# A hybrid decoder step: a reordered projection loop, and a recurrence by dependent products in place of transition matrices

### What does this kernel compute?

```
p, z  = columns of (h @ w_in)                       # h: 520 tokens x 1024
xs    = p + (shifted p - p) * mu                    # r, wl, k, v, al
decay = exp(-exp(w0-dependent(tanh(wl) @ w_decay2)))
a     = sigmoid(a0 + al @ w_a2)
kk    = k * k_k, scaled to norm 1 per head ;  k = k * (1 + (a-1) * k_a)
step:  Sk = S kk
       S  = S * decay - Sk (kk * a)^T + v k^T       # 16 heads, S is 64x64
       o  = S r
o      = groupnorm(o) * gn_g + gn_b + sum(r*k*r_k) * v ;  o *= silu(z)
y      = x + gate * ((sig(g_a) * (o_a @ w_pa) + sig(g_b) * (o_b @ w_pb)) @ w_out)
```

### Which lines change?

In the loop the low-rank product of the decay for the next pair moves into the iteration before, between the transposes of the values and the gram A; the one of the rate stays behind the gram KB0. The key norms move from behind the transposes to right behind the value projection. The queries (kk) are no longer transposed; they are stored as they are. The gram A now has its own record. In the chain the transition matrices go: for each chunk the state is multiplied by the queries, the stored part is added on VectorE, and the sum is multiplied by (keys times inverse); a decayed state and the stored values' part are added. Heads go in two groups of four pairs. GpSimd forms the decayed state plus stored part for each chunk. The first two chunk pairs are loaded during attention, into tiles that attention has done with.

```
@@ -517,31 +512,37 @@
                 last = mm(bank[h][:, 0:HT], M.c("ones"), lsq[:, r_, F[h]], start=(r_ == 0), stop=(r_ == 1))
...
-        def lora(i):
+        def lora_tiles(i, n):
+            rows = halves[n]
+            for h in range(2):
+                for cols in halves:
+                    last = mm(bank[2 * n + h][cols, 0:FS[h].stop - FS[h].start], wlo[rows, i * P + cols.start:i * P + cols.stop], la[rows, FS[h]], start=True, stop=True)
+            return last
+
+        def decay_lora(i):
             if i == 0:
                 pe.wait_ge(la_ok, 1)
                 pe.wait_ge(wlo_in, 32)
                 pe.wait_ge(kva_rt, 1)
             else:
                 pe.wait_ge(v_sb, 2 * i)
+            lora_tiles(i, 0).then_inc(lw_mm, 1)
+
+        def gate_lora(i):
+            if i > 0:
                 pe.wait_ge(r_sb, i)
...
-            for h in range(2):
...
-            last.then_inc(lora_mm, 1)
+            lora_tiles(i, 1).then_inc(lora_mm, 1)
...
@@ -587,33 +588,29 @@
...
-                mm(a[halves[1], 2 * P:3 * P], zD[:, 0, NC, :], M.c("ident"), start=True, stop=True)
                 last = by_heads(mm, b[:, 2 * P:2 * P + NR], M.c("ones")[:, 0:RH], rkp[:, :])
-            elif job == "VZ":
+            elif job == "V":
                 for m in range(4):
-                    nc.tensor.transpose(a[:, m * P:(m + 1) * P], tV[:, m * P:(m + 1) * P], M.c("ident"))
-                for m in range(4):
-                    last = nc.tensor.transpose(b[:, m * P:(m + 1) * P], zD[:, 0, 2 * m:2 * m + 2, :].rearrange("p c t -> p (c t)"), M.c("ident"))
+                    last = nc.tensor.transpose(a[:, m * P:(m + 1) * P], tV[:, m * P:(m + 1) * P], M.c("ident"))
...
@@ -629,32 +626,31 @@
...
+        decay_lora(0)
         for i in range(NP + 1):
             g, more = i - 1, i < NP
-            if more:
-                lora(i)
             grams(g, "KB0")
             if more:
+                gate_lora(i)
                 keys(i)
             if i == 0:
                 query_latent(0)
             grams(g, "KB1")
             if more:
                 values(i)
-            grams(g, "S", "VZ")
-            if more:
                 norms(i)
             if i == 0:
                 query_latent(1)
+            grams(g, "S", "V")
+            if i + 1 < NP:
+                decay_lora(i + 1)
+            if i == NP:
+                pe.wait_ge(v_sb, 2 * NP)
+                wide_tiles(pe, nc, M, N_ZA, hT[:, :, W0:T], bank[1:3], range(2))
             grams(g, "A")
             if more:
                 receptance(i)
             grams(g, "W")
-            if i == NP - 1:
-
-                pe.wait_ge(v_sb, 2 * NP)
-                pe.wait_ge(r_sb, NP)
-        wide_tiles(pe, nc, M, N_ZA, hT[:, :, W0:T], bank[1:3], range(2))
 
...
 
...
+        cumulate(0)
         for i in range(NP + 1):
             g, more = i - 1, i < NP
-            if more:
-                cumulate(i)
             grams(g, "KB0")
+            if g >= 0:
+                mix_values(g)
             if more:
                 mix_keys(i)
             grams(g, "KB1")
             if more:
                 unscaled(i)
+                key_max(i)
             grams(g, "S")
             if more:
                 written_keys(i)
-                mix_values(i)
-            grams(g, "VZ")
+                factors(i)
+            if i + 1 < NP:
+                cumulate(i + 1)
             if more:
-                key_max(i)
-                factors(i)
                 mix_receptance(i)
             grams(g, "W")
...
+        def decayed(c):
+
+            of = s_of(c)
+            for g, n in enumerate(four):
+                if c == NC:
+                    pool.wait_ge(first, 64)
+                    pool.wait_ge(br_mm, 2)
+                else:
+                    pool.wait_ge(st_ok, st_count(c - 1, g))
+                q.tensor_tensor(DSW[:, n], of[:, n], bc(M.dec[:, n, place(c)], C, 2), ALU.mult)
+                if c < NC:
+                    pool.wait_ge(w_in[buf(c)], 16 * loads(c))
+                pool.drain()
+                q.tensor_tensor(DSW[:, n], DSW[:, n], w8[:, n] if c == NC else wk[buf(c)][:, c % 2, n], ALU.add).then_inc(d_ok, 1)
+
+        for c in steps:
+            if c != 0:
+                decayed(c)
 
...
+        def pair_by_keys(k, part):
+
+            pe.wait_ge(bd_in[k % 2], 16 * (k // 2 + 1))
+            if k > 0:
+                pe.wait_ge(g_ok, k + 1)
+            for p in range(NP)[four[part]]:
+                for h in range(2):
+                    for e in range(2):
+                        last = by_keys(bank[e], 2 * k + e, bd[k % 2], h ^ e, p)
+            if part == 1:
+                last.then_inc(g_mm, 1)
+
+        def corrected(c):
+
+            n = z8 if c == NC else zk[buf(c)][:, place(c) % 2]
+            if c == NC:
+                pe.wait_ge(first, 64)
+            else:
+                pe.wait_ge(z_in[buf(c)], 16 * loads(c))
+            for g in range(2):
+                if c != NC:
+                    pe.wait_ge(st_ok, st_count(c - 1, g))
+                for p in range(NP)[four[g]]:
+                    for h, rows in enumerate(halves):
+                        last = mm(bank[2 + g][rows, p % 4 * C:(p % 4 + 1) * C], n[rows, p, :], s_of(c)[rows, p, :], start=True, stop=True)
+                last.then_inc(x_mm, 1)
+
+        def state(c):
+
+            pe.wait_ge(g_ok, 1 if c == NC else c // 2 + 2)
+            keys = G[3] if c == NC else G[2 * buf(c) + c % 2]
+            for g in range(2):
+                if c == 0:
+                    pe.wait_ge(ak_in[0], 16)
+                    pe.wait_ge(st_ok, st_count(NC, g))
+                else:
+                    pe.wait_ge(x_ok, x_count(c, g))
+                if c == NC:
+                    pe.wait_ge(br_ok, 2)
+                for p in range(NP)[four[g]]:
+                    for h, rows in enumerate(halves):
+                        last = mm(bank[4 + g][rows, p % 4 * C:(p % 4 + 1) * C], keys[rows, p, :], x_of(c)[rows, p, :], start=True, stop=True)
+                last.then_inc(st_mm, 1)
+
...
+        def outputs(e):
+
+            c = NC - 1 + e
+            pe.wait_ge(ro_in, 64)
+            pe.wait_ge(br_ok, 2)
+            pe.wait_ge(x_ok, x_count(c, 1))
...
-                    for rows, banks in parts:
...
+                for start, w, of in ((True, rq[e], s_of(c)), (False, BR[e], x_of(c))):
+                    for rows in halves:
+                        last = mm(bank[7 - e][rows, p * C:(p + 1) * C], w[rows, p, :], of[rows, p, :], start=start, stop=not start)
...
-        inverses_by_keys(M.x1, ((halves[1], NC), (halves[0], NC - 1)), 0)
-        pe.wait_ge(g_ok, 1)
-        pe.wait_ge(e_in[0], 16)
-        transitions(0, M.x1, [even]).then_inc(mr_mm, 1)
-        inverses_by_keys(M.x2, ((halves[1], NC),), 1)
-        pe.wait_ge(g_ok, 2)
-        transitions(0, M.x2, [(halves[1], bank[4:6])]).then_inc(ro_mm, 1)
-        pe.wait_ge(bd_in[0], 16)
-        inverses_by_keys(bd[0], ((halves[1], 0), (halves[0], 1)), 2)
-        pe.wait_ge(ident, 3)
+        for p in range(NP):
+            for h in range(2):
+                by_keys(bank[7], NC, M.x1, h, p)
+                last = by_keys(bank[6], NC - 1, M.x1, 1 - h, p)
+        last.then_inc(br_mm, 1)
+        for p in range(NP):
+            for h in range(2):
+                last = by_keys(bank[5], NC, M.x2, h, p)
+        last.then_inc(br_mm, 1)
+        pair_by_keys(0, 0)
+        pair_by_keys(0, 1)
+        corrected(NC)
         state(NC)
+        state(0)
         outputs(1)
-        for k in range(4):
-            pe.wait_ge(g_ok, k + 3)
-            pe.wait_ge(e_in[(k + 1) % 2], 16 * ((k + 1) // 2 + 1))
-            if k == 0:
-                pe.wait_ge(ro_ok, 2)
-                pe.wait_ge(mr_ok, 2)
-            else:
-                pe.wait_ge(mr_ok, 2 * (2 * k + 1))
-            transitions(k + 1, bd[k % 2], [even, odd]).then_inc(mr_mm, 1)
-            if k < 3:
-                pe.wait_ge(bd_in[(k + 1) % 2], 16 * ((k + 1) // 2 + 1))
-                inverses_by_keys(bd[(k + 1) % 2], ((halves[1], 2 * k + 2), (halves[0], 2 * k + 3)), k + 3)
-            state(2 * k)
-            if k == 3:
-                pe.wait_ge(mr_ok, 2 * NC)
-                transitions(4, M.x1, [(halves[0], bank[2:4])]).then_inc(ro_mm, 1)
-            state(2 * k + 1)
-        outputs(0)
+        pair_by_keys(1, 0)
+        for c in range(1, NC):
+            corrected(c)
+            if c == NC - 1:
+                outputs(0)
+            k = (c + 1) // 2 if c % 2 else c // 2 + 1
+            if k < NC // 2:
+                pair_by_keys(k, c % 2)
+            state(c)
 
         def turned(which):
 
@@ -1989,8 +2005,8 @@
                     last = mm(bank[which][h, p * n:(p + 1) * n], og[h, which, p, :], M.c("ident")[h, h.start:h.start + n], start=True, stop=True)
             last.then_inc(gt_mm, 1)
 
-        pe.wait_ge(mr_ok, 2 * CH)
```

(214 more changed lines are left out.)

232 lines of the change are left out of this document (80 added, 152 removed).

### What did one profiled run look like?

One profiled execution on the slowest core, in us unless ns is written; L12 is line 12 of the kernel. 1 busy time (PEld: TensorE's weight loads), 2 busy tenths in 40 slices (PEclk: granted clock), 3 DMA queues, 4 the chain that ended last, 5 costly groups with the idle time before them and its releaser, 6 DMA issues.

```text
span 712.7 us, 17367 instructions; the slowest of 8 cores (701.4 to 712.7 us)
## 1 busy us (share of the span) xinstructions
PE 586.5 (82%) x6882; PEld 485.2 (68%) x6882; DVE 281.5 (39%) x631; ACT 248.3 (35%) x539; POOL 132.1 (19%) x226
## 2 busy tenths in 40 slices
PE   0779877989889889896657998899999877979975
PEld 0458756767668677676546998785455667978975
DVE  0350234364464575753207235331116650234531
ACT  1341253656656656553222112601563311021000
POOL 0000030000000288500168780000000060130000
PEclk9958969899999999998997697798999985786788
DMA  8787319147635736547895152350338071396173
GB/s 244 231 279 202 113 52 301 58 97 183 142 83 140 172 60 160 144 91 200 211 326 198 59 124 39 139 208 0 103 124 291 0 199 41 92 306 195 41 259 124
DMA packets 79231, 107.52 MB, mean 151 GB/s; under 512 B 64056, under 2 KB 64720, under 8 KB 69744
## 3 DMA queue, kind: packets, MB, share of 16 engines
q1 hardware_dynamic: 75408, 92.77, 44.8%
q0 software_dynamic: 2688, 10.58, 5.3%
q10 hardware_dynamic: 1056, 3.06, 1.6%
HBM read 90.25 MB, written 15.62 MB: 149 GB/s over the span
## 4 chain that ended last, share of the span: by engine, by line
PE 60%; issue 10%; POOL 7%; DMA 7%; DVE 6%; ACT 4%; SPq 3%; DVEq 1%; POOLq 1%; ACTq 0%
PE bank L485 17%; PE bank L127 8%; PE bank L1910 5%; DMA ring<-in_panels 4%; PE bank L1902 3%; POOL solver_tmp L1027 3%; POOL prelude L1029 2%; PE bank L497 2%; PE bank L1385 2%; PE bank L1346 2%; PE bank L1369 2%; PE bank L1927 2%; DMA cst<-in_cst 2%; PE bank L532 1%; PE bank L174 1%
## 5 line engine op out<-in xcount | busy, mean ns | idle before, releaser
L485 PE MATMUL bank<-hT,ring 128*128 128x260 f32 x576 | 132.7, 389 | 10.7 <-ACT pa_sa L699 10.7
L485 PEld LDWEIGHTS bank<-hT,ring 128*128 128x128 f32 x576 | 109.6, 193 | 30.2 <-issue 12.7
L127 PE MATMUL bank<-hT,ring 128*64 128x72 f32 (+1 forms) x1376 | 57.6, 251 | 16.4 <-POOLq L997 5.7
L127 PEld LDWEIGHTS bank<-hT,ring 128*64 128x64 f32 x1376 | 54.3, 158 | 21.0 <-issue 20.2
L1910 PE MATMUL bank<-work,cache 64*128 64x64 f32 x352 | 39.0, 337 | 4.1 <-ACT work L2004 4.1
L1910 PEld LDWEIGHTS bank<-work,cache 64*128 64x128 f32 x352 | 37.9, 249 | 4.8 <-issue 4.4
L1027 POOL TENSOR_TENSOR solver_tmp<-prelude 128x31 f32<-128x31 f32 (+15 forms) x62 | 36.0, 581 | 8.9
L1029 POOL TENSOR_TENSOR prelude<-prelude,solver_tmp 128x31 f32<-128x31 f32 (+15 forms) x62 | 35.5, 572 | 8.9
L1889 POOL TENSOR_TENSOR work<-cst,dec 64x512 f32<-64x512 f32 x12 | 13.1, 1088 | 102.7 <-DVE work L1800 64.6
L127 PE MATMUL bank<-oaT,ring 128*64 128x72 f32 x512 | 20.1, 247 | 10.2 <-DMA ring<-in_panels 6.3
L127 PEld LDWEIGHTS bank<-oaT,ring 128*64 128x64 f32 x512 | 19.5, 156 | 10.6 <-issue 10.6
(11 more groups left out here) (397 smaller groups left out, 1156.7 us busy)
## 6 DMA issues: line engine op xcount, KB each, us to landing
ring<-in_panels SPq DMA_DIRECT2D x63, 1024.0 KB, 8.6
cache<-rec_e SPq DMA_DIRECT2D x4, 1024.0 KB, 8.7
rec_w<-pa_wT SPq DMA_DIRECT2D x8, 352.0 KB, 4.9
rec_e<-pa_zT SPq DMA_DIRECT2D x16, 160.0 KB, 7.9
rec_e<-pa_akV SPq DMA_DIRECT2D x16, 160.0 KB, 6.3
hT<-in_x ACTq DMA_DIRECT2D x2, 1040.0 KB, 9.5
work<-rec_b SPq DMA_DIRECT2D x4, 512.0 KB, 8.3
work<-rec_w SPq DMA_DIRECT2D x12, 128.0 KB, 8.5
```

The lines of the kernel that those rows point to most:

```text
L127: last = mm(out[h], w[:, h], rhs, start=start, stop=stop)
L485: last = mm(out, w[:, k, :], hT[:, k, cols], start=(k == 0), stop=(k == KT - 1))
```

### What were the times without the change?

| what | value |
|---|---|
| median of 3 runs | 712.69 us (710.3 to 726.04) |
| profiled execution | 714.23 us, span of its slowest core 712.7 us |
| spans of the 8 cores | 701.4 to 712.7 us |
| PE busy | 586.5 us, 82% |
| DVE busy | 281.5 us, 39% |
| ACT busy | 248.3 us, 35% |
| POOL busy | 132.1 us, 19% |
| mean granted TensorE clock, core 0 | 0.878 |
| chain that ended last | PE 60%, issue 10%, POOL 7%, DMA 7%, DVE 6% |

### What was predicted before the run?

TensorE was taken to bound both loop and chain: 712.7 us less 22 (loop and stores) and 32 (chain) gives 659, taken as 661 us for a growing ring wait; between 645 and 681 us in 8 of 10 cases.

### Faster or slower?

Faster: a run takes 5.2% less time than it did.

The changed kernel takes 676.9 us (median of 6, 673.05 to 683.42), the kernel before beside it 719.51 us (median of 6); the ratio is 0.9475, 95% interval 0.9422 to 0.9528. That is 5.25% faster; 661 us had been forecast.

A forecast was written before the change was run, and what follows sets the result against it.

The forecast's parts named there:

- the loop's, which was to bring 22 us: Loop: removed waits and dropped transposes save about 20 us, two smaller stores per pair 2 us more.
- the step from the median core to the slowest one: Whole kernel: savings come straight off the 712.7 us, with no term for differences between cores.
- The chain's term: Chain of 85.6 us: transitions' 39.0 us go, query products add 15 us; 54 us in all, 32 us saved.
- the limit that it named: New chain: GpSimd's four half-bank passes per chunk, about 0.9 us each, make 4 us a chunk, close to TensorE's need.
- the waits around them: Chain: some 8 us of the 61 us left after exchanging the products were waits around the transitions.
- what comes off one iteration comes off all eight: Loop: eight iterations follow each other with few short TensorE waits, so each iteration's saving comes off the end.
- the 2 us that the two smaller stores were to give: Ahead of GpSimd's solver: two small stores fewer per pair save 2 us.
- The new wait for VectorE: Loop: gram KB0 waits for VectorE, whose queue behind the norms holds factors and next scan; about 6 us given back.
- the loop's 20 us: Loop: shorter waits for sigmoids, receptance and norm maximum plus dropped transposes, less a new wait, save about 20 us.
- the dropped transposes: Loop: no longer transposing the queries gives some 5 us over eight iterations.
- the 54 us of the sum: Whole kernel: 22 us from loop and stores and 32 us from the chain, taken off 712.7 us.

### Why was the prediction right in its direction, and where its steps failed?

The changed kernel took 676.9 us, ratio 0.9475 (0.9422 to 0.9528) to the kernel before, where 661 us had been forecast. Its quickest execution of all took 666.97 us. The steps that failed are the loop's, which was to bring 22 us and brought 11.7 us, and the step from the median core to the slowest one. The chain's term came out near its size, though the limit that it named did not bind.

The main cause of the gain is the chain. It fell from 87.6 to 51.3 us on the median core, 36.3 of the 50.4 us by which that core ended earlier. The transition matrices did cost that much, for two reasons that runs tell apart. With as many products of their size put back in pairs, used by nobody, the chain took 67.9 us: 16.6 us are the work itself. With 48 of them on one half of the rows, as the old kernel had them, it took 81.4 us: 13.5 us are this form, in which no two products run side by side and at which the granted clock stood at 0.50 (1.2 of 2.4 GHz) through ten us without a pause. Over the chain the mean granted clock was 0.90 in the changed kernel, 0.89 with the products in pairs, 0.80 with 48 on one half, and 0.75 before. The last 6.2 us were not isolated. They fit the old chain's second low stretch, where 32 products in pairs took 7.09 us instead of 3.72 us, just behind waits of 2.43 and 0.96 us. The Trainium skill, "TensorE: Matmul & The Clock Gate", section "HAM oscillation — how this bites in real kernels", tells of a kernel that waited for a transfer between short stretches of matmuls and fell back to the low clock each time. The trace here agrees in part: the second low stretch began behind two waits, which the trace lays to no transfer, and in the ten us of the first the clock stayed low though nothing was waited for.

Point by point:

- *The chain would save 32 us.* It saved 36.3 us. The sum took 39.0 us of busy time off, put 15 us for the products with the queries on, and then set a limit of 4 us a chunk for GpSimd's four passes. That limit was the wrong mechanism. The passes took 0.62 to 0.76 us, not 0.9 us, and VectorE waited 0.7 us for them in the whole chain. Taking the transitions' work and the waits around them off and the new products on gives 53 us by itself, so the sum did not rest on this limit. What interrupts TensorE in the new chain is the loading of the next pair's keys (5.16 us in the chain that ended last, 3.1 us of them idle time of TensorE), and pauses of up to 3.4 us that the trace lays to no other engine.
- *The loop and the stores behind it would save 22 us.* The chain started 11.7 us earlier. Here the step failed that what comes off one iteration comes off all eight. The waits did go (for the sigmoids from 10.7 to 2.3 us, for the receptance from 6.0 to 1.9 us, for the norms' maximum from 5.5 us to none), and an iteration fell from 27.83 to 25.49 us, as the sum had it. But two iterations run beside GpSimd's first inversions, and they take 57.1 us together before and 56.3 us after. VectorE's additions and products of two SBUF tiles take up to twice the time there (0.42 to 0.87 us), and TensorE waits 4.1 us for VectorE's factors. With these inversions left out the two iterations took 25.5 us each, and the chain started 4.8 us earlier. With those 4.8 us the loop's part would be 16.5 us, still 5.5 us under the 22 us; what took these was not isolated, nor were the 2 us that the two smaller stores were to give. The new wait for VectorE that the forecast priced at 6 us was this one (4.5 us); it was seen as a price over the whole loop, and not as what takes nearly all of the gain of these two iterations. The Trainium skill, "SBUF — State Buffer", section "Who interferes with whom", says that a VectorE instruction with two SBUF inputs contends with a GpSimd instruction that reads SBUF, and one with at most one such input, outside the two-port modes, does not. The trace agrees for additions and products: those of two SBUF tiles slowed, and the product that reads PSUM and one SBUF tile stayed at 0.41 us. The scan over two SBUF tiles did not slow (1.25 and 1.23 us).
- *Of the loop's 20 us, 5 us were laid to the dropped transposes, and the rest to the new order.* They can't be split so. With the old order, the new chain and the transposes dropped the kernel took 669.28 us (ratio 0.9361, 0.9293 to 0.9429), no more than the changed kernel, and its chain started 9.3 us earlier than before, of the 11.7 us; the iteration without GpSimd beside it took 26.08 us. With the new order alone, on the old chain and with the transposes, it took 706.59 us (ratio 0.9889, 0.9854 to 0.9924), and the chain started 11.5 us earlier. Either gives most of the gain alone: the two overlap.
- *The time is that of the slowest core.* The sum moved all cores alike. The median core ended 50.4 us earlier, near the 54 us of the sum, partly by luck: the chain gave 4 us more than forecast and the loop 10 us less. The slowest core ended 47.3 us earlier in the quickest execution (712.7 to 665.4 us), and less in the others. In the six executions behind the 676.9 us the slowest core lay 9.5 to 19.5 us over the median one, where it lay 5.6 us over it before, and this is a large part of the 16 us by which the forecast was too low. Why the cores lie further apart than before was not isolated.

### What carries over to other kernels?

Price a stage at the clock it was granted, and look what products ran there: small products on one half of the rows cost their serial time and held the clock down, so taking them out pays more than their work. When waits are taken out of an iteration, look in each stretch of the loop which engine is next, above all where GpSimd works beside VectorE: there the gain was under 1 us of the 4.7 us that two iterations gave elsewhere. Two changes that shorten the same iteration should be timed apart before their gains are added.

### What did the runs show of the hardware that was not expected?

- Sixteen products of 64 rows on one half of the rows, one behind the other, took 7.06 us at a granted clock of 0.50, with TensorE busy 10.00 of 10 us; sixteen in pairs on both halves took 1.93 us at the full clock (1.00).
- The new chain, with its pauses, kept a higher clock than the old one that was busier: 0.83 from 594 to 604 us with TensorE busy 5.52 of 10 us (changed kernel, core 3), and 0.57 from 640 to 665 us with TensorE busy 23.09 of 25 us (kernel before, core 6).
- A VectorE product of two SBUF tiles slowed from 0.42 to 0.87 us beside GpSimd's additions and products. One that reads PSUM and one SBUF tile did not slow (0.414 and 0.411 us), and neither did a scan over two SBUF tiles (1.245 and 1.231 us).
